# Dealing part of a weight stream to a second DMA ring, issued by ScalarE

### What is the reference?

```python
cs = silu(c)
sh1, sc1, g1, sh2, sc2, g2 = split(cs @ ada_w + ada_b, 6)       # 2048 x 12288
h = rms_norm(x, norm1_g) * (1 + sc1) + sh1
x = x + g1 * conformer_conv(h, ...)                             # 2048 x 4096, conv of 31 taps, 2048 x 2048
h = rms_norm(x, norm2_g) * (1 + sc2) + sh2
x = x + g2 * (square(relu(h @ mlp_w1)) @ mlp_w2)                # 2048 x 8192, 8192 x 2048
return rms_norm(x, final_g)
```

### What was edited?

ACT issues the odd units among the first 23, and the odd units from the eighth of the MLP up to the last eight, 40 of 136; SP skips them. ACT's first three units are issued behind c and ahead of x and the parameters. Later in the first stage ACT issues one ahead of making a chunk of h, and in the MLP one five units ahead of the unit whose high part it is about to split.

```diff
+LEAD = 5
+FIRST_UP = UNITS.index(("up", 0, 0))
+
+def by_act(unit):
+    return unit % 2 == 1 and (unit < KC + SLOTS or FIRST_UP + SLOTS <= unit < NU - TAIL_UNITS)
@@ block.sync
             for unit in range(NU):
+                if by_act(unit):
+                    continue
                 if unit >= SLOTS:
                     wait_used(sp, unit - SLOTS)
@@ block.scalar
+            def issue(unit):
+                if by_act(unit):
+                    if unit >= SLOTS:
+                        wait_used(act, unit - SLOTS)
+                    act.dma_start(slot(unit), dealt(stream[unit])).then_inc(raw_in[unit % SLOTS], 16)
+
             def split_hi(p):
                 unit, lo = PIECES[p]
+                if lo == 0 and unit + LEAD >= FIRST_UP + SLOTS:
+                    issue(unit + LEAD)
                 wait_unit(act, unit)
@@
             act.dma_start(crow[:], c.rearrange("(a n) -> a n", a=1)).then_inc(c_in, 16)
+            for unit in range(SLOTS):
+                issue(unit)
             act.dma_start(xh[:].rearrange("p k t -> p (k t)"), dealt(x.rearrange("p k t -> p (k t)"))).then_inc(x_in, 16)
@@
             for k in range(KC):
                 act.wait_ge(ada_used, 2 * k + 2)
+                issue(k + SLOTS)
                 act.activation(modb[:, SC1 + k:SC1 + k + 1], mod[:, SC1 + k:SC1 + k + 1], ACT.Identity,
```

### Where does the old version spend its time?

How to read it: one execution, slowest core, us unless ns; L and a number is a source line. 1 busy time by engine, 2 the same in 40 slices (tenths; PEclk the granted TensorE clock), 3 DMA queues, 4 the chain that set the end, 5 groups by cost and what they waited for, 6 DMA issues and landing times.

```text
span 853.6 us, 5452 instructions; the slowest of 8 cores (849.6 to 853.6 us)
## 1 busy us (share of the span) xinstructions
PE 541.1 (63%) x1800; PEld 308.9 (36%) x1800; DVE 642.9 (75%) x980; ACT 326.8 (38%) x373; POOL 0.7 (0%) x6
## 2 busy tenths in 40 slices
PE   4200068888983454558778888777777787877621
PEld 2100023333331111113456665455554454545411
DVE  0797726898989995445478887777777777777886
ACT  2121100000001400000467776666657666676422
POOL 0000000000000000000000000000000000000000
PEclk9999999999997586679899999999999999999955
DMA  8999999999999999999999999999999999999994
GB/s 271 341 346 349 342 347 344 344 336 334 345 344 345 346 346 346 347 340 348 347 341 338 348 344 347 338 349 347 340 342 343 346 348 333 348 344 346 340 324 147
DMA packets 22366, 287.26 MB, mean 337 GB/s; under 512 B 2497, under 2 KB 3137, under 8 KB 4417
## 3 DMA queue, kind: packets, MB, share of 16 engines
q1 hardware_dynamic: 22032, 285.75, 97.4%
q10 hardware_dynamic: 306, 1.17, 0.5%
HBM read 286.38 MB, written 0.52 MB: 336 GB/s over the span
## 4 chain that ended last, share of the span: by engine, by line
DMA 56%; DVE 29%; PE 8%; ACT 5%; issue 2%; ACTq 0%; DVEq 0%
DMA raw<-stream 53%; DVE wlo L733 11%; DVE raw L624 10%; PE ps L258 8%; DVE conv L671 6%; ACT whi L431 4%; DMA pr<-par 3%; ACT relu L544 0%; DVE h L747 0%; DVE conv L668 0%; DVE u L655 0%; DVE normed L741 0%; ACTq L436 0%; DVE hid L759 0%; DVE x L774 0%
## 5 line engine op out<-in xcount | busy, mean ns | idle before, releaser
L733 DVE TENSOR_TENSOR wlo<-raw,whi 128x2048 fp32r<-128x2048 f32 x128 | 288.2, 2288 | 75.1 <-ACT whi L431 74.8
L431 ACT ACTIVATE whi<-raw 128x2048 fp32r<-128x2048 f32 x128 | 239.0, 1905 | 92.4 <-DMA raw<-stream 87.8
L624 DVE SCALAR_TENSOR_TENSOR raw<-raw,cs 128x2048 f32<-128x2048 f32 (+2 forms) x102 | 216.3, 2162 | 58.0 <-DMA raw<-stream 58.0
L258 PE MATMUL ps<-raw,h 128*94 128x512 f32 x256 | 120.6, 623 | 108.7 <-DMA raw<-stream 108.7
L258 PEld LDWEIGHTS ps<-raw,h 128*94 128x94 f32 x256 | 42.0, 170 | 176.8 <-issue 169.8
L258 PE MATMUL ps<-raw,z 128*64 128x512 f32 x128 | 72.6, 725 | 51.9 <-DMA raw<-stream 45.3
L258 PE MATMUL ps<-wlo,hid 128*128 128x512 f32 x256 | 79.5, 434 | 37.6 <-DVE wlo L733 35.9
L671 DVE SCALAR_TENSOR_TENSOR conv<-u,pr,conv 128x64 f32<-128x64 f32 x480 | 94.7, 277 | 0.0
L258 PE MATMUL ps<-wlo,h 128*128 128x512 f32 x256 | 78.8, 432 | 24.4 <-DVE wlo L733 22.7
L258 PE MATMUL ps<-whi,h 128*128 128x512 f32 x256 | 77.1, 426 | 13.2 <-ACT whi L431 6.7
L258 PE MATMUL ps<-whi,hid 128*128 128x512 f32 x256 | 73.0, 407 | 8.0 <-ACT whi L431 8.0
(11 more groups left out here) (77 smaller groups left out, 242.0 us busy)
## 6 DMA issues: line engine op xcount, KB each, us to landing
raw<-stream SPq DMA_DIRECT2D x128, 2048.0 KB, 34.9
raw<-stream SPq DMA_DIRECT2D x12, 1024.0 KB, 33.8
raw<-stream SPq DMA_DIRECT2D x7, 512.0 KB, 30.0
xh<-x ACTq DMA_DIRECT2D x1, 752.0 KB, 15.7
out<-normed SPq DMA_DIRECT2D x2, 192.0 KB, 2.3
raw<-stream SPq DMA_DIRECT2D x1, 256.0 KB, 20.8
raw<-stream SPq DMA_DIRECT2D x2, 128.0 KB, 17.7
pr<-par ACTq DMA_DIRECT2D x1, 167.6 KB
```

The lines of the kernel that those rows point to most:

```text
L258: return pe.matmul(to, stationary, moving, start=first, stop=last, skip_group_check=True)
L431: act.activation(whi[:, p % WS, :], slot(unit)[:, lo:lo + PIECE], ACT.Copy).then_inc(whi_done, 1)
L624: dve.scalar_tensor_tensor(source, source, 1.0, cs[:, at:at + n], ALU.mult, ALU.mult, accum_out=mod[:, column:column + 1]).then_inc(ada_us ...
L733: dve.tensor_tensor(wlo[:, p % WS, :], slot(unit)[:, lo:lo + PIECE], whi[:, p % WS, :].bitcast(F32), ALU.subtract).then_inc(wlo_done, 1)
```

### How long did it take before?

| what | value |
|---|---|
| median of 3 runs | 856.49 us (855.84 to 858.56) |
| the profiled execution | 855.34 us, span of its slowest core 853.6 us |
| busy: DVE, PE, ACT | 75%, 63%, 38% of the span |
| HBM read | 286.38 MB, 336 GB/s over the span |
| SP's ring, ACT's ring | 97.4% and 0.5% of the 16 DMA engines' span |
| chain that ended last | DMA 56%, DVE 29%, PE 8%, ACT 5%, issue 2% |

### What did the forecast say?

The prediction took DMA transfers to bound the kernel almost end to end. Engines dry at 50.5 us, first slot free at 64.7 and data some 2 us later made a gap of about 16: 856.5 + 15.5 = 872 us, range 864 to 880.

### What happened to the run time?

Slower: a run takes 2.2% more time than it did.

The changed kernel took 875.08 us (median of 4 runs, 874.45 to 875.71), the kernel before 856.16 us beside it: 18.9 us more, a ratio of 1.0222 with an interval of 1.0208 to 1.0235. The profiled execution has a span of 873.9 us on its slowest core, 20.3 us more than before.

What follows compares the result with a forecast made beforehand.

Steps and rivals of the forecast that it cites:

- The main cause: At the start: x behind three 2 MB units lands late, the first slot frees late, and the DMA engines idle about 16 us.
- A lost microsecond of transfer stays lost: After the start: everything behind the gap goes at the transfers' pace, so the gap of about 16 us stays in the end.
- A second ring brings no rate: Whole kernel: the DMA engines are already busy 1.00 at 344 GB/s, so a second ring gives no higher rate.
- The MLP's issues on ACT cost nothing: In the MLP: ACT's issues wait for less than its own splits do, engines keep units queued; nothing put down.
- the term for x's landing: At the start: nearly all of 15.85 MB lands first, engines run dry at 50.5 us, x is done at about 48.5.
- the 16.2 us from x to the first free slot: First stage: the chain from x's landing to the first free slot takes 16.2 us, so 48.5 becomes 64.7.
- From there to the first data: After the first slot comes free at 64.7 us: data flow again some 2 us later.
- the half microsecond taken off for overlap: In the sum: the gap of about 16 us, minus a little overlap, was entered as 15.5.
- The way to the other side: Strongest case against the forecast: a higher rate or ACT's ring served first, about 851 us; chance of faster 0.08.
- an ACT ring that is served first: Rival at the start: x lands near 24 us and no gap opens, about 851 us; chance of faster overall 0.08.
- two full rings that hide gaps between packets: Rival: rate up 3% over the third of units dealt to both rings, plus the lead, about 851 us; faster 0.08.
- The prediction's argument against the first: First 45 us: ACT's ring had only 8.9% of the engines' time for its small packets, which speaks against priority.

### Why was the prediction right, and where its sum was short?

The forecast was 872 us, slower; the change took the kernel from 856.16 to 875.08.

- **The main cause holds: x comes too late, and the transfers stop.** All seven slots for the weights are filled at the start, and the first comes free only after x has landed, been normalised and met the first unit. With three 2 MB units ahead of x on ACT's ring x landed at 51.27 us instead of 17.00, the first slot was free at 67.46 instead of 34.83, and the DMA engines stood idle for 19.4 us in all. With only these three units on ACT's ring and every later one back on SP's, the kernel was 18.0 us slower than before, with 18.0 us of idle DMA engines; with all 40 units on ACT's ring but x and the parameters ahead of them, it was 0.3 us slower, with an interval that includes no change (ratio 0.9998 to 1.0020).
- **A lost microsecond of transfer stays lost: holds.** Transfers bound what follows, at 341 to 347 GB/s in every stretch from 100 to 800 us, so nothing later makes up for a hole. The idle time of the DMA engines and the loss agreed in each kernel with a hole: 19.4 and 18.9 us in the changed one, 18.0 and 18.0 with its first three units alone on ACT's ring, 10.8 and 10.2 with two units ahead of x.
- **A second ring brings no rate: holds.** From 640 to 740 us, with the units dealt evenly, it was 345 GB/s at a DMA share of 0.99, against 344 at 1.00 with one ring. The Trainium skill, page "DMA: Bandwidth & Descriptors", section "Issuing engines are not separate DMA queues", says that transfers issued by different engines run on the same 16 DMA engines and interleave, and that several issuers save only the time to issue; by that no gain was to be had, and the trace agrees with its 345 to 344 GB/s.
- **The MLP's issues on ACT cost nothing: holds.** The prediction put nothing down for the issues that ACT makes there. They take it 0.54 us each, and this vanishes in a kernel that waits for transfers: with x and the parameters first, ACT's 40 issues together stood within the 0.3 us.
- **The size was short by some 3 us, most of it in the term for x's landing.** The prediction had the DMA engines run dry at 50.5 us and x done 2 us before that, at 48.5. x landed at 51.27, and the engines were dry at some 51.5. Behind x on its ring stood only the parameters, 0.38 MB, which at 345 GB/s are 1.1 us and not 2. The end did not come at the full rate either: the last 0.91 MB, from 48 us on, took some 3.5 us, where 345 GB/s make 2.6. And half a microsecond lies between the end of x's last packet, at 50.77, and ACT's start on x. SP's ring was ahead of ACT's (8.34 of its 8.39 MB at 48 us, against 6.60 of 7.46), and no run took that lead away. By the count of packets it is not what made x late: with four units of 128 packets on one ring, and three units and x's 128 on the other, even turns from the start would have ended x together with SP's ring, behind the same bytes. The Trainium skill, page "DMA: Bandwidth & Descriptors", section "Queues, rings and completion order", says that each engine goes round the rings that it has work for, packet by packet; the trace agrees, with 345 packets of SP's ring and 344 of ACT's from 10 to 40 us. Of the other terms, the 16.2 us from x to the first free slot held as summed. From there to the first data it was 2.9 us, where 2 had been put, and the half microsecond taken off for overlap was not there.
- **The way to the other side did not come.** The prediction's rivals, at about 851 us, were an ACT ring that is served first, so that x lands near 24 us, and two full rings that hide gaps between packets. Neither came: x landed at 51.27, and the rate was 345 GB/s against 344. The prediction's argument against the first, that ACT's ring had 8.9% of the engines' time in the first 45 us, was weak: with 1.17 MB to move it would have had as small a share if served first. What spoke against it before the change is that these 1.17 MB took until 30.10 us, when DVE's wait for the parameters ended. The 851 does not follow from its own terms either: 3% over a third of 856 us are some 8 us, which makes 848.

### What carries over to other kernels?

In a kernel that transfers bound, ask of a change in the order of issue what frees the first buffer, and whether this comes before the prefetch that fills all buffers has landed: here seven slots of weights lasted to about 51 us, and x had to land some 19 us before that. A small load that a chain of work hangs on goes ahead of bulk on its ring: on one chip x landed at 17.01, 30.67, 43.26 and 52.65 us with 0, 1, 2 and 3 units ahead of it. Dealing the bulk to another ring takes away the very lane that let the small load pass. Lateness ahead of that point was nearly free (x 13.7 us later for 1.6 us of time), and behind it it cost nearly its full length, so the measure to look at is the DMA share by stretch, not the wait of an engine.

### What did the runs show of the hardware that had not been expected?

In the changed kernel ACT issued its first unit at 1.30 us and SP its own first at 0.74, yet by 6.5 us SP's ring had moved 71 packets and ACT's only the 2 of c; from 6.5 to 10 us the two went evenly, 31 to 32. ACT's ring started as late in the kernel before, where x stood at its head, issued at 1.29 us: 78 packets to 2 by 6.5 us. After the hole the first data came 2.7 us after ACT's issue at 67.73; in the kernel with only its first three units on ACT's ring they came 1.4 us after SP's issue at 68.95. What makes ACT's ring start later was not tested.

In each kernel with units ahead of it x landed 2 to 3 us later than its ring's bytes had suggested (51.27 for 48.5, 43.26 for 40, 30.67 for 28 to 29). Of this 0.5, 1.1 and 1.1 us lie between the end of x's last packet (50.77, 42.16 and 29.60 us) and ACT's start on x. In the first of them the parameters and the slow end account for most of the rest; in the other two the rest stays open.
